# A decoder trunk's opening: the first modulation by width halves, two gate units on the first half of h, idle wide products, and the bias tables moved into the FFN

## The chip, the cores and the metric

The kernel runs on one core of one Trainium2 chip. The metric is the device time of one execution in microseconds. Three runs of the kernel before gave 1429.51, 1430.33 and 1430.44, so its median is 1430.33 us.

## The reference

Two decoder layers over x (256 tokens, width 1024), all in float32. Each layer has three sub-layers, each wrapped in the same way, with shift, scale and gate taken from c by one matrix:

```python
c_act = silu(c)
mod = (c_act @ ada_w[l] + ada_b[l]).reshape(bsz, 3, 3, 1024)      # ada_w[l]: 1024 x 9216
h = rms_norm(x, ln_pre[i]) * (1 + scale) + shift
x = x + res_w * gate * rms_norm(fn(h), ln_post[i])
fn = FFN:    (silu(h @ w_gate) * (h @ w_up)) @ w_down             # 1024 -> 2816 -> 1024
fn = mixing: three attentions (sliding window with sinks and bias, native sparse, stick-breaking),
             merged by gates, then one output projection
```

Only the first sub-layer of layer 0 matters here, the first FFN: nothing of it can start until the shift and scale columns of mod for this sub-layer are known, and those need 1024 rows of ada_w times 2048 columns, 8.4 MB.

## The kernel before, in words

All products run as three products of rounded operands: a float32 operand is split into a high part (rounded, `_hi`) and a low part (the rest, `_lo`), and `three` (L1362 to L1367) adds hi*hi, lo*hi and hi*lo. Weights come in units of 1 MB. A unit is loaded by SP into `w_raw` (three slots, `load`), its high part is made by ACT (`hi_parts`, L583), its low part by DVE (`lo_parts`, L869), and PE uses it from a ring of four slots. Each engine's order is written out by hand in its own block, and semaphores tie them.

The FFN takes its 2816 hidden columns in 11 steps of 256. A step j has three units: GA(j), the gate and up weights for rows 0 to 511 of h; GB(j), the same for rows 512 to 1023; and D(j), the down weights. For each of the two token tiles PE adds GA and GB into one PSUM bank (`gate_up`, 12 products of 128x512 a tile and unit), ACT takes the silu of its gate half (L664), DVE multiplies it by the up half (L991, counted in `act_done`), PE turns the result (`turn`, L1440), ACT and DVE split it (L670, L999), and the down projection adds 12 products a tile into banks 0 to 3 (`down`). GA(j+1) and GB(j+1) come ahead of D(j). Between these DVE also sums rows of ada_w for later gates and shifts (`gate_sum`, L1010 and L1013, in steps 0 and 1; `ada_sum`, L1041 and L1045, from step 2 on).

The opening, which the change rewrites:

- SP loads 16 blocks of 128 rows of ada_w into four buffers (`first_modulation`, L458): eight for the 1024 shift columns, then eight for the 1024 scale columns. A block may be issued when the sum four before it is done. x and the norm tables follow the first four blocks, and units 0, 1 and 2 (GA, GB of step 0, GA of step 1) stand between and behind the rest.
- DVE multiplies each block by its column of c_act and adds it up (`first_sum`, L1165 and L1168). Between the sums it copies the tables that PE turned (L1175 to L1179), inverts and scales x (L901, L906) and makes the low parts of units 0 and 1.
- ACT squares x for its norm (L588, L589), scales half of it (L610), makes the high parts of units 0 and 1, then issues the loads of the bias tables (2 x 1 MB, L760) and of the masks.
- PE turns the scaled x into banks 0 to 3 (`h_columns`, L1393) and reduces the two sums over partitions with a matrix of ones (`first_columns`, L1617, eight products that each appear as two records).
- DVE makes shift and gain (L875 to L882), and DVE and ACT apply them by quarters of the width and round (L913, L617, L626, L921); the first FFN product follows.

## Time and profile before

| | |
|---|---|
| median of three runs | 1430.33 us |
| the profiled execution | 1430.92 us |
| its span | 1429.1 us |
| PE busy | 1355.6 us (95%) |
| DVE busy | 1005.9 us (70%) |
| ACT busy | 695.6 us (49%) |
| DMA | 300.30 MB, 210 GB/s on average |
| first FFN product | at 48.83 us of the span |

The profile lists for each engine when its instructions started and what ended an idle time ahead of them. In the timeline a line gives the start, the time from the first start to the last end, the engine, the line of the kernel, the operation and how many are merged. The engines' starts in the opening are what to read here: the time at which one engine's product is needed by the next.

### The profile page before, as it was taken

What the parts mean: (1) busy time and instruction counts of PE and PEld (TensorE: products, weight loads), DVE (VectorE), ACT (ScalarE), POOL (GpSimd) and SP (SyncE); (2) the same over time, 40 slices, a digit from 0 to 9 for tenths busy, and PEclk for the clock granted to TensorE, in tenths of its full rate; (3) what the DMA queues carried; (4) which work ended last, traced back from release to release, by engine and by line L of the source; (5) the groups of instructions that cost most, each with busy time, mean ns of one, the idle gap of its engine ahead of it and who ended that gap; (6) DMA issues with size and microseconds to landing.
All of it is one profiled execution on the core that took longest, in us unless ns stands there. A gap on an engine that the chain in (4) does not pass through costs nothing.

```text
span 1429.1 us, 18714 instructions
## 1 busy us (share of the span) xinstructions
PE 1355.6 (95%) x7413; PEld 1139.4 (80%) x7413; DVE 1005.9 (70%) x1475; ACT 695.6 (49%) x997; POOL 1.2 (0%) x9
## 2 busy tenths in 40 slices
PE   2799999999999999999999999999999999999998
PEld 1688888998877787888888888899887777788886
DVE  5687886487887657678766787766778766667443
ACT  2533434544666537433455344374455753743342
POOL 0000000000000000000000000000000000000000
PEclk9799999999999999999999999999999999999999
DMA  9998985654444554898827899737334545387550
GB/s 332 320 328 301 306 301 166 185 146 148 133 147 134 185 169 143 301 313 302 300 84 246 309 319 317 251 98 204 133 110 145 174 151 174 100 301 247 177 177 30
DMA packets 209927, 300.30 MB, mean 210 GB/s; under 512 B 11911, under 2 KB 145807, under 8 KB 209840
## 3 DMA queue, kind: packets, MB, share of 16 engines
q1 hardware_dynamic: 206872, 296.49, 62.4%
q10 hardware_dynamic: 2968, 2.62, 0.6%
q8 instruction: 59, 0.97, 0.3%
q14 instruction: 28, 0.23, 0.0%
HBM read 298.00 MB, written 1.07 MB: 209 GB/s over the span
## 4 chain that ended last, share of the span: by engine, by line
PE 67%; DVE 12%; ACT 10%; issue 5%; DMA 3%; SPq 2%; ACTq 0%; DVEq 0%
PE ps L1365 20%; PE ps L1367 20%; PE ps L1366 20%; ACT w_hi L583 4%; DVE w_lo L869 4%; PE ps L1378 2%; DMA arena<-in_ada_w 1%; PE ps L1440 1%; ACT arena L701 1%; DMA w_raw<-in_w_in 1%; SPq L540 1%; PE ps L1760 1%; PE ps L1405 1%; DVE arena L1344 1%; DVE x L953 1%
## 5 line engine op out<-in xcount | busy, mean ns | idle before, releaser
L869 DVE TENSOR_TENSOR w_lo<-w_raw,w_hi 128x2048 fp32r<-128x2048 f32 x204 | 466.4, 2289 | 164.3 <-ACT w_hi L583 164.2
L583 ACT ACTIVATE w_hi<-w_raw 128x2048 fp32r<-128x2048 f32 x204 | 389.5, 1910 | 188.8 <-PE ps L1367 151.3
L1365 PE MATMUL ps<-w_hi,h_hi 128*128 128x512 f32 (+2 forms) x1056 | 405.9, 384 | 9.6 <-DVE h_lo L921 9.6
L1367 PE MATMUL ps<-w_hi,h_lo 128*128 128x512 f32 (+2 forms) x1056 | 398.8, 378 | 0.0
L1366 PE MATMUL ps<-w_lo,h_hi 128*128 128x512 f32 (+2 forms) x1056 | 398.8, 378 | 0.0
L1365 PEld LDWEIGHTS ps<-w_hi,h_hi 128*128 128x128 f32 x1056 | 199.5, 189 | 47.5 <-issue 10.2
L1367 PEld LDWEIGHTS ps<-w_hi,h_lo 128*128 128x128 f32 x1056 | 199.4, 189 | 37.4
L1366 PEld LDWEIGHTS ps<-w_lo,h_hi 128*128 128x128 f32 x1056 | 199.7, 189 | 34.4
L1365 PE MATMUL ps<-w_hi,act_hi 128*128 128x512 f32 x480 | 190.2, 396 | 3.8 <-DVE arena L1124 3.8
L1366 PE MATMUL ps<-w_lo,act_hi 128*128 128x512 f32 x480 | 188.7, 393 | 0.0
L1367 PE MATMUL ps<-w_hi,act_lo 128*128 128x512 f32 x480 | 188.3, 392 | 0.0
L1045 DVE SCALAR_TENSOR_TENSOR arena<-arena,c_act 128x512 f32<-128x512 f32 x182 | 136.3, 749 | 3.7
L1365 PEld LDWEIGHTS ps<-w_hi,act_hi 128*128 128x128 f32 x480 | 91.2, 190 | 23.7 <-issue 4.7
L1367 PEld LDWEIGHTS ps<-w_hi,act_lo 128*128 128x128 f32 x480 | 91.2, 190 | 19.3
L1366 PEld LDWEIGHTS ps<-w_lo,act_hi 128*128 128x128 f32 x480 | 91.3, 190 | 18.6
L670 ACT ACTIVATE act_hi<-ps 128x512 fp32r<-128x512 f32 x44 | 26.3, 597 | 147.6 <-PE ps L1440 147.6
L1365 PE MATMUL ps<-h_hi,w_hi 128*128 128x256 f32 x336 | 96.9, 288 | 0.0
L1366 PE MATMUL ps<-h_lo,w_hi 128*128 128x256 f32 x336 | 95.3, 284 | 0.0
L1367 PE MATMUL ps<-h_hi,w_lo 128*128 128x256 f32 x336 | 95.2, 283 | 0.0
L999 DVE TENSOR_TENSOR act_lo<-ps,act_hi 128x512 fp32r<-128x512 f32 x44 | 30.4, 690 | 82.0 <-ACT act_hi L670 82.0
L664 ACT ACTIVATE arena<-ps 128x256 f32<-128x256 f32 x88 | 33.8, 385 | 110.2 <-PE ps L1367 110.1
L1365 PEld LDWEIGHTS ps<-h_hi,w_hi 128*128 128x128 f32 x336 | 64.7, 193 | 0.3
(201 smaller groups left out, 1293.3 us busy)
## 6 DMA issues: line engine op xcount, KB each, us to landing
arena<-in_ada_w SPq DMA_DIRECT2D x52, 1024.0 KB, 7.4
w_raw<-in_w_in SPq DMA_DIRECT2D x104, 512.0 KB, 4.7
w_raw<-in_ffn_w_gate SPq DMA_DIRECT2D x88, 512.0 KB, 4.0
w_raw<-in_ffn_w_up SPq DMA_DIRECT2D x88, 512.0 KB, 5.1
w_raw<-in_ffn_w_down SPq DMA_DIRECT2D x88, 512.0 KB, 4.5
arena<-in_ada_w SPq DMA_DIRECT2D x40, 512.0 KB, 6.3
w_raw<-in_w_branch SPq DMA_DIRECT2D x24, 512.0 KB, 4.6
w_raw<-in_w_out SPq DMA_DIRECT2D x16, 512.0 KB, 4.2
```

The costliest lines, as they stand in the source:

```text
L540: sp.dma_start(w1[:, e, cs], rows[:, cs]).then_inc(w1_in, 16)
L583: act.activation(w_hi[:, u % RING, :], w_raw[:, u % RAW, :], ACT.Copy).then_inc(hi_ready, 1)
L664: act.activation(ffn_s[:, t, :], ps[:, GU + t, 0:FB], ACT.Silu).then_inc(silu_done, 1)
L670: act.activation(act_hi[:, 0, 2 * (j % 2):2 * (j % 2) + 2, :], ps[:, TB, :].rearrange("p (a b) -> p a b", b=S), ACT.Copy).then_inc(ahi_rea ...
L701: act.activation(job_p[:, b, P:3 * P], job_s[:, b, P:3 * P], ACT.Exp, bias=st[:, 3:4], accum_out=st[:, 5:6]).then_inc(front_done, 1)
L869: dve.tensor_tensor(w_lo[:, u % RING, :], w_raw[:, u % RAW, :], w_hi[:, u % RING, :].bitcast(F32), ALU.subtract).then_inc(lo_ready, 1)
L999: dve.tensor_tensor(act_lo[:, 0, 2 * (j % 2):2 * (j % 2) + 2, :], ps[:, TB, :].rearrange("p (a b) -> p a b", b=S), act_hi[:, 0, 2 * (j % 2 ...
L1045: ins = dve.scalar_tensor_tensor(out=acc, in0=src[:, c], scalar=c_act[:, k:k + 1], in1=acc, op0=ALU.mult, op1=ALU.add)
L1365: pe.matmul(out_, lh, rh, start=first, stop=False, skip_group_check=True)
L1366: pe.matmul(out_, lh, rl, start=False, stop=False, skip_group_check=True)
L1367: return pe.matmul(out_, ll, rh, start=False, stop=last, skip_group_check=True)
L1378: ins = pe.matmul(ps[:, MODB, 256 + i:256 + i + WIDE], src[:, i * P:i * P + P], ones[:, :], start=True, stop=True, skip_group_check=True)
```

## The change

Everything lies in the first sub-layer and ahead of it.

- The 16 blocks of ada_w now hold half of the width each: 512 shift columns and the 512 scale columns that go with them (two runs of 2 KB a row). After eight blocks shift and scale of h's first half are complete. `first_columns` and the new `first_shift_gain` run once for each half, with a PSUM bank each (7 and 6).
- The opening's units 1 and 2 change places: unit 1 is GA of step 1, unit 2 is GB of step 0. SP loads four units, not three, ahead of the gate's rows. PE computes GA(0) and GA(1) for both tiles as soon as h's first half is there, reduces the second half's sum, then does GB(0), GB(1) and D(0). So that two steps can be open at once, step 1's gate and up results go to banks 0 and 2 (`gate_bank`), and D(0), which writes these banks, waits for step 1's products with silu (`act_done`).
- DVE applies shift and gain to tile 0's first half and tile 1's second half, ACT to the others (`by_dve`). All h low parts stay on DVE.
- PE gets eleven products of the identity with x, 128x512 in float32, whose results nothing reads: two ahead of the turning of x, two behind it, two after the first columns, three ahead of the second columns and two after them.
- ACT scales tile 0 of x before it squares tile 1. The loads of the two bias tables move behind FFN steps 4 and 5, those of the masks behind step 6.

```diff
--- before.py
+++ after.py
...
 
         def quarter(l, s, t, q):
 
+            if l == 0 and s == 0:
+                return q // 2 * 4 + t * 2 + q % 2 + 1
             return ((l * NSUB + s) * TOK + t) * 4 + q + 1
+
+        def by_dve(l, s, t, q):
+
+            return (q // 2 == t) if l == 0 and s == 0 else q < 2
...
+        def gate_bank(l, f, j, t):
+
+            return 2 * t if l == 0 and f == 0 and j == 1 else GU + t
...
-        def ffn_unit(q):
-
+        def ffn_unit(q, opening):
+
+            if opening and q in (1, 2):
+                return ("GA", "GB")[q - 1], 2 - q
             if q < 2:
...
 
                 if n >= 4:
                     sp.wait_ge(ada_done, n - 3)
-                b, k = n // KC, n % KC
-                sp.dma_start(ada_raw[:, n % 4, :],
-                             A["ada_w"][0, k * P:k * P + P, b * D:b * D + D]).then_inc(ada_full[n % 4], 16)
+                h, k = n // KC, n % KC
+                sp.dma_start(ada_raw[:, n % 4, :].rearrange("p (b x) -> p b x", b=2),
+                             A["ada_w"][0, k * P:k * P + P, 0:2 * D].rearrange("p (b x) -> p b x", b=2)[:, :, h * HALF:h * HALF + HALF])\
+                    .then_inc(ada_full[n % 4], 16)
...
-            for n in range(4, 8):
+            for n in range(4, 7):
                 first_modulation(n)
             load(0, 0)
-            for n in range(8, 12):
+            for n in range(7, 9):
                 first_modulation(n)
             load(0, 1)
+            for n in range(9, 12):
+                first_modulation(n)
+            load(0, 2)
             for n in range(12, 16):
                 first_modulation(n)
-            load(0, 2)
+            load(0, 3)
             for k in range(4):
                 first_gate(k)
...
-                for q in range(3 if start else 0, FFN_UNITS):
+                for q in range(4 if start else 0, FFN_UNITS):
                     load(l, k0 + q)
...
+            def bias_load(i):
+
+                if i == 0:
+                    act.wait_ge(scratch_out, 16)
+                act.dma_start(bias[:, HEADS * i:HEADS * i + HEADS, :],
+                              bass.AP(tensor=A["scratch"].tensor, offset=i * 8 * 384, ap=[[1, P], [384, 8], [1, 256]])).then_inc(setup_in[2], 16)
...
                 for j in range(FSTEPS - 1):
-                    step(j, max(3 * j, 1), lambda i: hi_parts(l, k0 + 3 * j + AHEAD + i))
+                    step(j, max(3 * j, 1 if opened else 2), lambda i: hi_parts(l, k0 + 3 * j + AHEAD + i))
+                    if not opened and j in (4, 5):
+                        bias_load(j - 4)
+                    if not opened and j == 6:
+                        mask_loads()
...
             for t in range(TOK):
                 rms_of_x(0, 0, t)
-            for t in range(TOK):
                 scale_x(0, 0, t)
             hi_parts(0, 0)
+            act.wait_ge(first_mods, 3)
+            for q in range(2):
+                round_quarter(0, 0, 0, q)
+            for q in range(2):
+                shift_quarter(0, 0, 1, q)
+                round_quarter(0, 0, 1, q)
             hi_parts(0, 1)
-            act.wait_ge(scratch_out, 16)
-            sc = A["scratch"]
-            for i in range(2):
...
+            hi_parts(0, 2)
             act.wait_ge(mod_made, mods_before(0, 0))
-            high_h(0, 0, 0)
-            high_h(0, 0, 1)
-            hi_parts(0, 2)
+            for q in (2, 3):
+                shift_quarter(0, 0, 0, q)
+                round_quarter(0, 0, 0, q)
+            for q in (2, 3):
+                round_quarter(0, 0, 1, q)
             hi_parts(0, 3)
...
-            dve.wait_ge(setup_pe, 2)
-            dve.tensor_copy(vec[0:8, :, 0:384], ps[0:8, 4:6, 0:384]).then_inc(setup_dve, 1)
...
+            def first_shift_gain(h, made):
+
+                cols = ps[:, FIRST_BANK[h], 256:256 + KC]
+                c0 = 4 * h
+                dve.wait_ge(setup_pe, 9 + h)
+                made.counted(dve.tensor_tensor(modc[:, 0, c0:c0 + 4], cols[:, 0:4], adab_t[:, c0:c0 + 4], ALU.add))
+                made.done(dve.tensor_tensor(modc[:, 0, KC + c0:KC + c0 + 4], cols[:, 4:8], adab_t[:, KC + c0:KC + c0 + 4], ALU.add))
+                made.done(dve.scalar_tensor_tensor(out=mod_a[:, 0, c0:c0 + 4], in0=modc[:, 0, KC + c0:KC + c0 + 4], scalar=1.0,
+                                                   in1=ln_t[:, 0, c0:c0 + 4], op0=ALU.add, op1=ALU.mult))
+
+            for n in range(4):
                 first_sum(n)
+            dve.wait_ge(setup_pe, 2)
+            dve.tensor_copy(vec[0:8, :, 0:384], ps[0:8, 4:6, 0:384]).then_inc(setup_dve, 1)
             dve.wait_ge(setup_pe, 8)
...
-            for n in range(8, 10):
-                first_sum(n)
+            dve.wait_ge(setup_dve, 4)
+            first_sum(4)
             for t in range(TOK):
                 invert_x(0, 0, t)
                 scale_high(0, 0, t)
+            first_sum(5)
+            first_sum(6)
             lo_parts(0, 0)
-            for n in range(10, 14):
+            first_sum(7)
+            first_sum(8)
+            first_shift_gain(0, Own(dve, first_mods))
+            for q in range(2):
+                shift_quarter(0, 0, 0, q)
+            for q in range(2):
+                low_quarter(0, 0, 0, q)
+            first_sum(9)
+            for q in range(2):
+                low_quarter(0, 0, 1, q)
+            lo_parts(0, 1)
+            for n in range(10, 16):
                 first_sum(n)
-            lo_parts(0, 1)
-            for n in range(14, 16):
-                first_sum(n)
-            dve.wait_ge(setup_pe, 10)
-            shift(0, 0, 0)
-            gain(0, 0, KC)
-            dve.wait_ge(mod_made, mods_before(0, 0))
+            lo_parts(0, 2)
+            first_shift_gain(1, mods)
+            for q in (2, 3):
+                shift_quarter(0, 0, 1, q)
             for t in range(TOK):
-                for q in range(2):
-                    shift_quarter(0, 0, t, q)
-                for q in range(4):
+                for q in (2, 3):
                     low_quarter(0, 0, t, q)
-            for k in range(2, AHEAD):
-                lo_parts(0, k)
+            lo_parts(0, 3)
...
-                        ins = three(ps[:, GU + t, :], (h_hi[:, kc, ts], h_lo[:, kc, ts]), (wh[:, c], wl[:, c]),
...
                 gate_up(k0, 0, 0, 0, first=True)
-                gate_up(k0 + 1, 1, 0, 0, first=True, between=None if first else lambda: h_columns(l, 2 * f, 1))
-                gate_up(k0, 0, 0, 1, first=True)
-                gate_up(k0 + 1, 1, 0, 1, first=True)
-                for j in range(1, FSTEPS):
+                if first:
+                    gate_up(k0, 0, 0, 1, first=True)
+                    for t in range(TOK):
+                        gate_up(k0 + 1, 0, 1, t, first=True)
+                    pe.wait_ge(first_mods, 3)
+                    idle_products(MODB, 3)
+                    first_columns(1)
+                    idle_products(MODB, 2)
+                    for t in range(TOK):
+                        gate_up(k0 + 2, 1, 0, t, first=True)
+                    gate_up(k0 + 3, 1, 1, 0)
+                    turn(0)
+                    gate_up(k0 + 3, 1, 1, 1)
+                    for t in range(TOK):
+                        pe.wait_ge(act_done, 2 * n + 3 + t)
+                        down(k0 + 4, 0, t)
+                else:
+                    gate_up(k0 + 1, 1, 0, 0, first=True, between=lambda: h_columns(l, 2 * f, 1))
+                    gate_up(k0, 0, 0, 1, first=True)
+                    gate_up(k0 + 1, 1, 0, 1, first=True)
+                for j in range(2 if first else 1, FSTEPS):
                     for t in range(TOK):
                         gate_up(k0 + 3 * j - 1, 0, j, t)
...
+                pe.wait_ge(ada_done, KC * h + KC)
+                for i in range(KC):
+                    ins = pe.matmul(ps[:, FIRST_BANK[h], 256 + i:256 + i + WIDE], ada_acc[:, h * D + i * P:h * D + i * P + P], ones[:, :],
+                                    start=True, stop=True, skip_group_check=True)
                 ins.then_inc(setup_pe, 1)
+
+            def idle_products(bank, n):
+
+                for i in range(n):
+                    pe.matmul(ps[:, bank, :], ident[:, :], x[:, 0, 0:512], start=True, stop=True, skip_group_check=True)
...
+            pe.wait_ge(x_in, 16)
+            pe.wait_ge(setup_dve, 3)
+            idle_products(GU, 2)
             for t in range(TOK):
                 h_columns(0, 0, t)
+            idle_products(GU, 2)
             first_columns(0)
-            first_columns(1)
+            idle_products(GU, 2)
             pe.wait_ge(setup_dve, 4)
```

On DVE, from h's first low parts to the shift and gain that end the sums (`h_lo` is a low part of h, `w_lo` one of a unit, L1168 and L1202 are sums); before:

```order
L869 TENSOR_TENSOR w_lo<-w_raw,w_hi 128x2048 [waits hi_ready]
L1168 SCALAR_TENSOR_TENSOR arena<-arena,c_act 128x1024 [waits ada_done,ada_full2]
L1168 SCALAR_TENSOR_TENSOR arena<-arena,c_act 128x1024 [waits ada_done,ada_full3]
L1168 SCALAR_TENSOR_TENSOR arena<-arena,c_act 128x1024 [waits ada_done,ada_full0]
L1168 SCALAR_TENSOR_TENSOR arena<-arena,c_act 128x1024 [waits ada_done,ada_full1]
L869 TENSOR_TENSOR w_lo<-w_raw,w_hi 128x2048 [waits hi_ready]
L1168 SCALAR_TENSOR_TENSOR arena<-arena,c_act 128x1024 [waits ada_done,ada_full2]
L1168 SCALAR_TENSOR_TENSOR arena<-arena,c_act 128x1024 [waits ada_done,ada_full3]
L875 TENSOR_TENSOR modc<-ps,adab_t 128x8 [waits setup_pe]
```

and now:

```order
L957 TENSOR_TENSOR h_lo<-arena,h_hi 128x2x128 [waits hhi_ready] x2
L905 TENSOR_TENSOR w_lo<-w_raw,w_hi 128x2048 [waits hi_ready]
L1202 SCALAR_TENSOR_TENSOR arena<-arena,c_act 128x1024 [waits ada_done,ada_full2]
L1202 SCALAR_TENSOR_TENSOR arena<-arena,c_act 128x1024 [waits ada_done,ada_full3]
L1202 SCALAR_TENSOR_TENSOR arena<-arena,c_act 128x1024 [waits ada_done,ada_full0]
L1202 SCALAR_TENSOR_TENSOR arena<-arena,c_act 128x1024 [waits ada_done,ada_full1]
L1202 SCALAR_TENSOR_TENSOR arena<-arena,c_act 128x1024 [waits ada_done,ada_full2]
L1202 SCALAR_TENSOR_TENSOR arena<-arena,c_act 128x1024 [waits ada_done,ada_full3]
L905 TENSOR_TENSOR w_lo<-w_raw,w_hi 128x2048 [waits hi_ready]
L1211 TENSOR_TENSOR modc<-ps,adab_t 128x4 [waits setup_pe]
```

The low part of a third unit now stands between the last sum and the shift and gain, and h's first half ahead of the sums.

On PE, at the start of the first down projection (operand `act_hi`); before:

```order
L1366 MATMUL ps<-w_lo,h_hi 128x512
L1367 MATMUL ps<-w_hi,h_lo 128x512
L1365 MATMUL ps<-w_hi,act_hi 128x512 [waits alo_ready,lo_ready]
L1366 MATMUL ps<-w_lo,act_hi 128x512
L1367 MATMUL ps<-w_hi,act_lo 128x512
```

and now:

```order
L1419 MATMUL ps<-w_lo,h_hi 128x512
L1420 MATMUL ps<-w_hi,h_lo 128x512
L1418 MATMUL ps<-w_hi,act_hi 128x512 [waits alo_ready,lo_ready,act_done]
L1419 MATMUL ps<-w_lo,act_hi 128x512
L1420 MATMUL ps<-w_hi,act_lo 128x512
```

The down projection gained the wait for `act_done`.

On PE, between the units on h's first half and those on its second (L1693 are idle products, L1686 the columns), only in the change:

```order
L1420 MATMUL ps<-w_hi,h_lo 128x512
L1693 MATMUL ps<-x,ident 128x512 [waits first_mods]
L1693 MATMUL ps<-x,ident 128x512 x2
L1686 MATMUL ps<-ones,arena 128x64 [waits ada_done]
L1686 MATMUL ps<-ones,arena 128x64 x7
L1693 MATMUL ps<-x,ident 128x512 x2
L1418 MATMUL ps<-w_hi,h_hi 128x512 [waits hlo_ready,lo_ready]
```

The three idle products stand ahead of the wait for the last sum, the two behind it ahead of the wait for h's second half.

## Rows read from the trace of the kernel before

**Rows 1.** The page, busy time of each engine with its share of the span.

```profile
PE 1355.6 (95%) x7413; PEld 1139.4 (80%) x7413; DVE 1005.9 (70%) x1475; ACT 695.6 (49%) x997; POOL 1.2 (0%) x9
```

**Rows 2.** Timeline of PE: start, length, engine, line, what [idle before, releaser].

```profile
4.27 2.72 PE L1608 MATMUL ps<-arena 33*8 33x384 f32 x4 [1.20 <-DVE arena L1155]
...
14.82 0.44 PE L1623 MATMUL ps<-ident,arena 48*128 48x48 f32 x2 [7.83 <-DMA arena<-in_cmp_pos]
...
27.21 3.67 PE L1393 MATMUL ps<-ident,arena 128*128 128x128 f32 x16 [11.16 <-ACT arena L610]
30.67 2.11 PE L1617 MATMUL ps<-ones,arena 128*128 128x64 f32 x16
42.80 3.67 PE L1617 MATMUL ps<-ones,arena 128*128 128x64 f32 x16 [10.02 <-DVE arena L1168]
48.83 0.76 PE L1365 MATMUL ps<-w_hi,h_hi 128*128 128x512 f32 x1 [2.36 <-DVE h_lo L921]
...
54.94 0.43 PE L1367 MATMUL ps<-w_hi,h_lo 128*128 128x512 f32 x1
...
74.08 0.39 PE L1365 MATMUL ps<-w_hi,act_hi 128*128 128x512 f32 x1
```

**Rows 3.** Timeline of DVE from the table copies to step 1's products.

```profile
20.98 0.20 DVE L1175 COPY ln_t<-ps 128x48 f32<-128x48 f32 x1
...
21.43 0.27 DVE L1179 COPY pos_t<-ps 64x128 f32<-64x128 f32 x1
...
29.60 2.29 DVE L869 TENSOR_TENSOR w_lo<-w_raw,w_hi 128x2048 fp32r<-128x2048 f32 x1 [2.08 <-ACT w_hi L583]
31.81 5.44 DVE L1168 SCALAR_TENSOR_TENSOR arena<-arena,c_act 128x1024 f32<-128x1024 f32 x4
...
46.51 0.17 DVE L875 TENSOR_TENSOR modc<-ps,adab_t 128x8 f32<-128x8 f32 x1 [3.77 <-PE ps L1617]
...
63.35 0.42 DVE L991 TENSOR_TENSOR arena<-arena,ps 128x256 f32<-128x256 f32 x1 [1.11 <-ACT arena L664]
...
75.95 0.74 DVE L991 TENSOR_TENSOR arena<-arena,ps 128x256 f32<-128x256 f32 x2
```

**Rows 4.** Timeline of ACT: x's tile 1 squared, x scaled, h rounded.

```profile
16.52 1.04 ACT L588 ACTIVATE arena<-x 128x1024 f32<-128x1024 f32 x1
...
17.68 0.29 ACT L589 ACTIVATE stat<-stat,eps_t 128x1 f32<-128x1 f32 x1
...
26.43 1.34 ACT L610 ACTIVATE arena<-x,stat 128x512 f32<-128x512 f32 x2 [8.46 <-DVE stat L901]
...
47.81 0.42 ACT L626 ACTIVATE h_hi<-arena 128x256 fp32r<-128x256 f32 x1 [15.26 <-DVE arena L913]
...
50.68 0.42 ACT L626 ACTIVATE h_hi<-arena 128x256 fp32r<-128x256 f32 x1
...
55.48 3.71 ACT L583 ACTIVATE w_hi<-w_raw 128x2048 fp32r<-128x2048 f32 x2
```

**Rows 5.** DMA rates over 0 to 24 us, a window of 2, the mixer at 380 to 410.

```profile
GB/s 0 0 7 109 82 167 82 239 382 403 430 423 416 410 423 410 423 437 423 358 289 211 282 314 410 416 423 389 410 403 377 357 355 345 355 394 391 396 416 430
...
34.00:36.00 2.00, 0.00 (x0) 0.00 (x0) 1.79 (x3) 0.00 (x0) 0.00 (x0) 0.63 0.99 280
...
GB/s 0 85 238 399 399 432 421 126 0 0 0 22 68 208 401 399 309 14 0 0 0 0 0 0 22 235 303 396 410 426 290 16 0 0 0 0 8 117 295 407
```

**Rows 6.** The page, DMA queue of ACT: packets, MB, share of 16 engines' span.

```profile
q10 hardware_dynamic: 2968, 2.62, 0.6%
```

**Rows 7.** Windows of opening and step 5 (busy, clock, DMA share, GB/s); DVE waits.

```profile
20.00:30.00 10.00, 2.79 (x13) 2.79 (x14) 5.26 (x12) 3.13 (x3) 0.00 (x0) 1.00 1.07 384
...
137.90:154.70 16.80, 16.80 (x78) 13.91 (x77) 13.53 (x14) 6.91 (x7) 0.00 (x0) 1.00 0.91 313
...
145.37 0.49 DVE L1041 TENSOR_SCALAR arena<-arena,c_act 128x512 f32<-128x512 f32 x1 [0.42 <-DMA arena<-in_ada_w]
...
155.29 0.69 DVE L999 TENSOR_TENSOR act_lo<-ps,act_hi 128x512 fp32r<-128x512 f32 x1 [2.20 <-ACT act_hi L670]
```

More of the change, by code:

```diff
@@ L48 @@
 WIDE = 64
+HALF = D // 2
 ADA_WIDTH = D // 2
@@ L229, in trunk_program @@
         GU, TB, MODB = 4, 6, 7
+        FIRST_BANK = (7, 6)
         QB, MB, SB, MID, OB = 0, 2, 4, 6, 7
@@ L245, in trunk_program @@
         ada_done = sem("ada_done")
+        first_mods = sem("first_mods")
         cols_ps = sem("cols_ps")
@@ L406, in unit_parts @@
             if 0 <= q < FFN_UNITS:
-                kind, j = ffn_unit(q)
+                kind, j = ffn_unit(q, l == 0 and f == 0)
                 if kind == "D":
@@ L663, in step @@
                             act.wait_ge(unit_used, used(l, k0) + end)
-                        act.activation(ffn_s[:, t, :], ps[:, GU + t, 0:FB], ACT.Silu).then_inc(silu_done, 1)
+                        act.activation(ffn_s[:, t, :], ps[:, gate_bank(l, f, j, t), 0:FB], ACT.Silu).then_inc(silu_done, 1)
                         if j == 0 and t == 0 and opened:
@@ L1426, in gate_up @@
                             wait_h(l, 2 * f, kc, t)
-                        ins = three(ps[:, GU + t, :], (h_hi[:, kc, ts], h_lo[:, kc, ts]), (wh[:, c], wl[:, c]),
+                        ins = three(ps[:, gate_bank(l, f, j, t), :], (h_hi[:, kc, ts], h_lo[:, kc, ts]), (wh[:, c], wl[:, c]),
                                     kc == 0, kc == KC - 1)
@@ L1610, in _, with first_columns @@
             ins.then_inc(setup_pe, 1)
-            def first_columns(b):
-                pe.wait_ge(ada_done, KC * b + KC)
-                for c in range(KC):
-                    i = b * KC + c
-                    ins = pe.matmul(ps[:, MODB, 256 + i:256 + i + WIDE], ada_acc[:, i * P:i * P + P], ones[:, :], start=True, stop=True,
-                                    skip_group_check=True)
+            def first_columns(h):
+                pe.wait_ge(ada_done, KC * h + KC)
+                for i in range(KC):
+                    ins = pe.matmul(ps[:, FIRST_BANK[h], 256 + i:256 + i + WIDE], ada_acc[:, h * D + i * P:h * D + i * P + P], ones[:, :],
+                                    start=True, stop=True, skip_group_check=True)
                 ins.then_inc(setup_pe, 1)
+            def idle_products(bank, n):
+                for i in range(n):
+                    pe.matmul(ps[:, bank, :], ident[:, :], x[:, 0, 0:512], start=True, stop=True, skip_group_check=True)
             pe.wait_ge(setup_in[0], 64)
```

32 lines of the change are left out of this document (15 added, 17 removed).

## The prediction

> **What bounds the kernel now.** I read the page first: PE is busy 95% of the span [rows 1], and the list of waits holds no wait of PE between 62 and 230 us. The whole kernel after the opening is therefore one PE chain, and a change of the opening is worth what it moves the point from which PE never waits again. I take as that point D, the first product of the first down projection, at 74.08 us [rows 2]. Then I read the opening engine by engine in the timeline. PE transposes the norm tables at 14.82, the normalised x at 27.21, reduces the two column sums at 30.67 and 42.80, and starts the FFN at 48.83. The reader should see the start-to-start times there: 16 column products take 2.11 us at 30.67 and 3.67 us at 42.80, the same work at 2.4 and at 1.2 GHz; PE had stood idle for 10 us between. The FFN itself runs at 0.43 us a product until about 55.1, and at 0.23 after [rows 2]. DVE sets the pace ahead of that: sums, low parts, then shift and gain at 46.51 [rows 3].
>
> All sums are against the profiled execution: 1430.92 us, its span 1429.1. The median of the runs is 1430.33, 0.59 lower, and I apply the difference to the median.
>
> **The change, step by step.** Call T1 and T2 the starts of the shift and gain for h's first and second half on DVE. Before, there is only one such moment, 46.51.
>
> Up to T1. The norm tables are still turned at 14.82, because the DMAs ahead of them are the same; they are done at about 16.1. The copies take 0.72 (20.98 to 21.70) and end near 16.9; sum 4 ends at 18.2 (four sums take 5.44, so 1.34 each, the last to its end 1.3) [rows 3]. The statistics of x now alternate with its scaling on ACT, so tile 1's square starts only after tile 0 is scaled: 18.3 + 0.1 + 0.65 (two scalings take 1.34), then 1.45 to its root (16.52 to 17.97) [rows 4], 20.5. Inverting and DVE's own half of the scaling take about as long as ACT's half, 0.6: DVE goes on at 21.1, a stall of about 1.7 that was not there before. Sums 5 and 6: 23.8. Low part 0 (2.2 from start to next start, 29.60 to 31.81): 26.0. Sums 7 and 8: 27.3, then 28.1. PE's first columns start at 27.4: 2.1 us at full clock, 3.7 at half [rows 2]. PE's two idle products end near 24, so the clock may have fallen; I take half, T1 = 31.2 (full: 29.7).
>
> T1 to T2. Rounding starts T1 + 1.3, and the six ACT steps (round, round, shift, round, shift, round) take 3.3 (47.81 to 51.10); the high part takes 1.9 [rows 4]. So low part 1 starts at T1 + 6.6 and ends at + 8.8; the two h low parts and sum 9 fit in that wait. Six sums are 8.0, low part 2 2.2: T2 = T1 + 19.0 = 50.2. The second columns (2.1) lie under low part 2. T2 is 3.7 later than 46.51: DVE does more ahead of it (low part 2, h's first half, the stall on the root), and that is the first price.
>
> The sums need their rows in time. Each row of ada_w is now two runs of 2 KB and not one of 4 KB. The first DMAs reach 410 to 437 GB/s with 4 KB rows; the mixer's transfers, with runs of 1 and 2 KB, reach 426 to 432 [rows 5], so I charge nothing; the lower bound of rates that I saw with mixed queues, 280 [rows 5], came with the bias tables, which are gone from here. A transfer is issued when the sum four before it is done, so in a row of sums it has 4.0 us, of which the bytes take 1.25 at 420 GB/s: I take that as enough. The Trainium skill ("DMA: Bandwidth & Descriptors", Measured) gives 341 GB/s for a 1 MB transfer alone and less for smaller ones; by it the sixteen transfers (8.39 MB) would take 24.6 us, an estimate, about 4.6 longer than at 422, and the time would be some 4 us higher. The rows of queued transfers speak against it.
>
> T2 to D. ACT: shift and round twice and two roundings, done at T2 + 3.8; high part 3 + 1.9 (two take 3.71) [rows 4]; low part 3: T2 + 8.0. The two products with silu: T2 + 8.8. PE's second half of step 0 starts at about T2 + 2 and is done by then; unit 3 (two times 2.7, and the turn 0.6) ends at T2 + 14. But D now also waits for step 1's products, because step 1's gate and up results stand in banks 0 and 2, which the down projection overwrites. On DVE these come after four gate sums, three low parts and one act_lo: 63.77, the end of the pair at 63.35, to 75.95 [rows 3], 12.2 us. So D = T2 + 8.8 + 12.2 + 0.5 = T2 + 21.5 = 71.7, against 74.08: **-2.4**. PE stands idle for 7.5 us before D. This is what I expect to take most of the gain.
>
> Restart. After 11 and after 10 us of idle the rows show the low clock, so I take D to start at 1.2 GHz. Bounds: 0, if it does not fall; 2.9, the FFN's start (48.83 to 55.1 at half); nearest is the transposes' restart, half from 27.21 to about 30.7, 3.5 us, of which half is lost [rows 2]: **+1.75**.
>
> Idle products. A product of 384 columns took 1.3 us with the clock low (two in 2.7, L1608) [rows 2], so one of 512 some 1.7, or 0.85 at full clock. The first six lie in waits for x and for sums 4 to 8 or beside DVE's shift; the three and two around the second columns lie beside sums 10 to 15 and after the columns, where h's quarters take 1.9 us. Cost 0 with the clock up. With that cover gone they cost what rival 2 says.
>
> Bias tables and masks, 2.62 MB on ACT's queue, 0.6% of the span in DMA time, so 8.6 us [rows 6], move into steps 4 to 6. A step of 16.8 us has DMA share 0.91, and 1.07 where it is saturated, so a step has 2.7 us of room; DVE waits 2.20 there for act_hi and 0.42 for ada_w [rows 7]. A table delays the SP queue by up to 4 us, about what this idle time and PE's distance cover. I charge 0; bounds 0 and +4. Issuing the six masks in step 6 holds ACT some 3.5 us ahead of one silu; the product that needs it comes over 3 us later. 0. The DMA time removed from the opening is worth nothing in itself, as DVE, not DMA, is the limit from T1 to T2.
>
> Sum: -2.4 + 1.75 = -0.65. Of 1430.92 that leaves 1430.3; of the median 1429.7.
>
> **Rivals.**
> 1. The clock stays up (nearly) everywhere: T1 at 29.7, so D 1.5 earlier, and no loss at D. -3.9: 1426.4. For it: the idle products are placed for it. Against: nothing runs on PE in the 7.5 us before D. The Trainium skill ("TensorE: Matmul & The Clock Gate", What's actually happening) has the clock low by default and released by activity; by that rule the idle products can help at T1 and cannot at D.
> 2. The other side, PE late in the opening: columns at half clock until 31.1, two idle products at 1.7 each until 34.5, 48 products of step 0 and 1 (10.9, and 1.75 more while the clock is low) until 47.2, three idle products 2.6, 49.8, columns 2.1: T2 = 51.9 and not 50.2, and with the idle products at half clock too 54. D shifts by as much: +1.1 to +3.2 in all, 1431.4 to 1433.5. It decides once PE ends step 1's first units later than about 45.5. For it: the clock was low at 27.21 and at 42.80, after 11 and 10 us of idle [rows 2], and here PE idles 3 us before the first columns. Against: at the FFN's start the clock did rise under such products, and the ones here come with 4 us to spare if it is up from the start.
> 3. The tables in steps 4 to 6 stop DVE, and through it PE: +1 to +4 over the sum, 1430.7 to 1433.7. It decides where SP's backlog passes DVE's idle 2.6 us of a step plus PE's distance. For it: DVE already waits for ada_w there. The Trainium skill ("DMA: Bandwidth & Descriptors", Rules for kernel authors) says that another issuing engine adds no bandwidth; by that rule, which the 280 GB/s beside the tables bear out, they do take SP's share. Against: the backlog has six more steps to drain.
>
> **Numbers.** Likeliest 1429.7 (chance 0.58); rival 1 0.20; rival 2 0.12; rival 3 0.10. One measurement tells about 0.2%, 2.9 us, from no change. Faster than 1427.5: rival 1 and the favourable edge of the likeliest, 0.25. Slower than 1433.2: the far ends of rivals 2 and 3, 0.12. Range: from rival 1 to the upper middle of 2 and 3, 1426.3 to 1432.8.
>
> **What would show it.** Right: T2 near 50, FFN products from about 35, one PE idle of 7 to 8 us ahead of the down projection released by DVE's product with silu, 0.43 us products for 3 to 6 us after it, D near 71.7, no PE wait from there on. Wrong: a T2 under 47 or D under 69 (gain of several us), the clock at full right after the gap, the columns of the second half waiting for PE's idle products, or PE waits between 100 and 200 us.

## The result, and the profile after

The changed kernel takes 1434.75 us (median of 11 runs, 1432.58 to 1436.38), the kernel before, beside it, 1429.99 (11 runs, 1428.10 to 1433.29). The ratio of the two is 1.0031, with a 95% interval of 1.0022 to 1.0039: slower, where 1429.7 was forecast with a range up to 1432.8. The change was measured a second time, with other runs of before beside it: 1.0017 (1.0002 to 1.0032). By means the two distances are 4.2 (plus or minus 1.2) and 2.5 (1.8) us, and 3.6 (1.0) with each weighted by its certainty. The loss of 3.6 us is the number to explain. The profiled execution took 1434.23 us, its span is 1432.4.

PE's timeline of the opening, changed kernel (L1697 turns the norm tables, L1686 makes the columns, L1418 to L1420 are the FFN's products; in brackets the idle time before the row and who ended it):

```profile
14.52 0.44 PE L1697 MATMUL ps<-ident,arena 48*128 48x48 f32 x2 [7.57 <-DMA arena<-in_cmp_pos]
...
26.78 2.66 PE L1686 MATMUL ps<-ones,arena 128*128 128x64 f32 x16 [2.92 <-DVE arena L1202]
...
38.24 0.50 PE L1418 MATMUL ps<-w_hi,h_hi 128*128 128x512 f32 x1 [0.56 <-DVE w_lo L905]
...
47.98 2.00 PE L1686 MATMUL ps<-ones,arena 128*128 128x64 f32 x16 [1.42 <-DVE arena L1202]
...
71.62 0.79 PE L1418 MATMUL ps<-w_hi,act_hi 128*128 128x512 f32 x1 [7.61 <-DVE arena L1027]
```

And DVE's (L1211 is the first operation of shift and gain, L1202 a sum, L1027 the product with silu):

```profile
20.05 0.16 DVE L937 RECIPROCAL stat<-stat 128x1 f32<-128x1 f32 x1 [1.63 <-ACT stat L608]
...
29.47 0.16 DVE L1211 TENSOR_TENSOR modc<-ps,adab_t 128x4 f32<-128x4 f32 x1 [2.09 <-PE ps L1686]
...
46.64 1.28 DVE L1202 SCALAR_TENSOR_TENSOR arena<-arena,c_act 128x1024 f32<-128x1024 f32 x1 [1.70 <-DMA arena<-in_ada_w]
...
50.04 0.16 DVE L1211 TENSOR_TENSOR modc<-ps,adab_t 128x4 f32<-128x4 f32 x1
...
71.15 0.75 DVE L1027 TENSOR_TENSOR arena<-arena,ps 128x256 f32<-128x256 f32 x2
```

Against [rows 2, 3] the structure is the forecast one: a stall of 1.63 us on the root, T1 at 29.47 (forecast 31.2), T2 at 50.04 (forecast 50.2), D at 71.62 (forecast 71.7) after 7.61 us of idle that DVE's product with silu ended. That T2 and D stand where they were forecast is luck: T1 was 1.7 us early, and the way from T1 to T2 was 1.6 us too long. Read by itself this trace has the change 0.4 us ahead at 230 us, and it still ends 3.3 us behind. Two things had to be found: whether this execution is a typical one, and what happens behind 230 us.

For the second, the windows of PE (start and end, length, PE busy with its instructions, granted clock, DMA share, GB/s) show the clock at the boundary (the end of a sub-layer) behind the mixer, in the changed kernel:

```profile
525.00:527.00 2.00, 2.00 (x14) 0.82 0.99 336
527.00:529.00 2.00, 2.00 (x6) 0.50 0.46 163
529.00:531.00 2.00, 2.00 (x8) 0.83 0.70 188
```

PE is busy all the time and still at 1.2 GHz for 3.4 us. The kernel before shows the same boundary at full clock (first line), but has such a stretch where its first FFN ends:

```profile
525.00:527.00 2.00, 2.00 (x18) 1.00 0.57 135
...
234.00:236.00 2.00, 2.00 (x17) 0.98 1.07 378
236.00:239.00 3.00, 3.00 (x8) 0.50 0.12 38
239.00:242.00 3.00, 3.00 (x14) 0.94 0.00 0
```

What stands ahead of it is the same at each boundary, sixteen products that lay the gate over the partitions (L1405), each over 8 rows of PE only:

```profile
233.88 2.05 PE L1405 MATMUL ps<-gt,ident 8*128 8x128 f32 x16
235.85 0.77 PE L1365 MATMUL ps<-w_hi,act_hi 128*128 128x512 f32 x1
236.42 0.63 PE L1366 MATMUL ps<-w_lo,act_hi 128*128 128x512 f32 x1
```

Behind 230 us and ahead of the last few microseconds the profiled execution of before has 13.6 us of half clock, that of the changed kernel 17.1. The places differ: 236, 727 and 1041 us in the one, 236, 526, 728 and 929 in the other.

### The profile page after: what moved, and what is told of

It is laid out like the page before. It is cut to its first block, busy times and chain, and to the rows that moved or that the text cites. A ratio compares the mean times of both kernels' runs of the same rounds, so it can differ in the third digit from the quotient of the medians.

```text
span 1432.4 us, 18764 instructions
## 1 busy us (share of the span) xinstructions
PE 1367.8 (95%) x7435; PEld 1142.3 (80%) x7435; DVE 1005.5 (70%) x1478; ACT 694.9 (49%) x997; POOL 1.2 (0%) x9
## 4 chain that ended last, share of the span: by engine, by line
PE 66%; DVE 13%; ACT 11%; issue 6%; SPq 2%; DMA 2%; ACTq 0%; DVEq 0%
PE ps L1418 20%; PE ps L1420 20%; PE ps L1419 20%; ACT w_hi L602 4%; DVE w_lo L905 4%; PE ps L1431 2%; ACT arena L740 1%; PE ps L1493 1%; SPq L559 1%; PE ps L1838 1%; PE ps L1458 1%; DMA w_raw<-in_w_in 1%; DVE arena L1397 1%; DVE x L989 1%; DVE arena L949 1%
## 5 line engine op out<-in xcount | busy, mean ns | idle before, releaser
L1418 PE MATMUL ps<-w_hi,h_hi 128*128 128x512 f32 (+2 forms) x1056 | 405.8, 384 | 8.4 <-DVE h_lo L957 7.8
L1420 PE MATMUL ps<-w_hi,h_lo 128*128 128x512 f32 (+2 forms) x1056 | 398.5, 377 | 0.0
L1418 PEld LDWEIGHTS ps<-w_hi,h_hi 128*128 128x128 f32 x1056 | 199.1, 189 | 47.5 <-issue 9.4
L1420 PEld LDWEIGHTS ps<-w_hi,h_lo 128*128 128x128 f32 x1056 | 199.1, 189 | 37.5
L1418 PE MATMUL ps<-w_hi,act_hi 128*128 128x512 f32 x480 | 191.6, 399 | 11.4 <-DVE arena L1027 7.6
L1420 PE MATMUL ps<-w_hi,act_lo 128*128 128x512 f32 x480 | 189.9, 396 | 0.0
L1418 PEld LDWEIGHTS ps<-w_hi,act_hi 128*128 128x128 f32 x480 | 92.1, 192 | 31.9 <-DVE arena L1027 8.0
L1420 PEld LDWEIGHTS ps<-w_hi,act_lo 128*128 128x128 f32 x480 | 91.8, 191 | 19.6
L1418 PE MATMUL ps<-h_hi,w_hi 128*128 128x256 f32 x336 | 96.5, 287 | 0.0
L1420 PE MATMUL ps<-h_hi,w_lo 128*128 128x256 f32 x336 | 95.0, 283 | 0.0
L1418 PEld LDWEIGHTS ps<-h_hi,w_hi 128*128 128x128 f32 x336 | 64.4, 192 | 0.3
```

The source lines that it names most:

```text
L1418: pe.matmul(out_, lh, rh, start=first, stop=False, skip_group_check=True)
L1420: return pe.matmul(out_, ll, rh, start=False, stop=last, skip_group_check=True)
```

## Experiments

Ratios are to runs of the kernel before on the same chip. Where the text says "gate point", it is the start of the row of sixteen gate products at the end of the first FFN, 233.88 in the trace of before and 233.49 in that of the changed kernel.

**Which part of the change.** The tables back in the opening:

```diff
             hi_parts(0, 0)
+            for i in range(2):
+                bias_load(i)
+            mask_loads()
             act.wait_ge(first_mods, 3)
```


> The changed kernel with the two bias loads and six mask loads issued in the opening again (on ACT's queue, after high part 0). Where the 4.8 us went: the trace of the changed kernel has the opening 0.4 us ahead of the kernel before at 121 and at 230 us, and 3.3 us behind at the end, so the loss lies behind 230 us. Theory A (the loss is clock: in that run the granted clock fell to 0.5 after the boundaries at 527 and 930 us and not at 1042): tables make no difference, 1433 to 1436. Theory B (the late tables disturb steps 4 to 6 and what follows): back near the kernel before, 1429 to 1431, with 0.4 to 3 us more in the opening if the tables take DMA time from the first rows of ada_w. Against B: no wait of PE between 100 and 200 us.

1436.02 us, 1.0032 (1.0020 to 1.0044): as the changed kernel. Undoing the move gains nothing. In its trace T1 to T2 takes 22.7 us, against 20.2 to 20.6 in six traces without the tables there, and D comes at 75.42. So in the opening the tables do hold up DVE; why the whole time does not show it stays open.

Without the eleven idle products (the calls of `idle_products` taken out):


> The changed kernel without its eleven idle products. Theory A: the idle products matter only to the clock before 32 us, where PE is not what is waited for, except at the first columns (2.66 us with them): 0 to +1.5 us on T1 (29.5 to 31), and so 1434 to 1437. Theory C (the idle products draw on what the clock gate grants later in the program): the half-clock stretches behind 500 us go, 1430 to 1432.

1435.01 us, 1.0023 (1.0010 to 1.0035). They cost nothing that can be told in the time, and they win nothing that can be told there. The trace has D at 75.05, behind a stretch of low clock from 51.5 to 58.3 us, where the changed kernel has 71.62 and, in a second trace below, 73.00. The falls behind 230 us stay (239, 331, 734, 932).

The kernel before with the tables alone moved into steps 4 to 6:


> The kernel before with only the bias and mask loads moved to steps 4 to 6 of the first FFN. Theory A: no difference, 1428 to 1433 like the kernel before, opening at most 0.5 us earlier. Theory B: the loss of the change comes with this part alone, 1434 to 1436.

1429.99 us, 0.9996 (0.9985 to 1.0008). With the first run this settles the tables for the time: no gain, no loss, and rival 3 falls as the cause. In the traces they are not quite free. In this one, and in the one without idle products (second line), PE waits for DVE's product with silu at the last step of the first FFN, while DVE's waits for rows of ada_w between 195 and 234 us add up to 4.3 us (0.9 in the kernel before):

```profile
229.89 0.66 PE L1449 MATMUL ps<-ident,arena 128*128 128x128 f32 x4 [0.35 <-DVE arena L1000]
```
```profile
233.71 0.66 PE L1493 MATMUL ps<-ident,arena 128*128 128x128 f32 x4 [0.86 <-DVE arena L1027]
```

From D to the gate point these two are about 1 us longer than their clock explains; the other traces with late tables are not.

The first four gate sums moved out of DVE's way:

```diff
-                        if j < ADA_FIRST and l == 0 and f == 0:
-                            gate_sum(4 * j + pair)
+                        if j == 1 and l == 0 and f == 0:
+                            gate_sum(2 * pair)
+                            gate_sum(2 * pair + 1)
```


> The changed kernel with the first four gate sums of DVE (5.4 us) moved from step 0 to step 1, behind the product with silu that releases the first down projection. If D, the first product of that projection, is worth one for one what it moves: D from 71.6 to 66 or 67 and the end 4 to 6 us earlier, 1429 to 1431, unless DVE, which then has eight sums in step 1 (10.7 us), makes PE wait in step 2: then 1432 to 1434. If the time does not follow D at all (the end is set by something behind 230 us), 1434 to 1436.

1438.39 us, 1.0047 (1.0029 to 1.0065), rather worse than the changed kernel. D does come earlier, by 3.8 us (5 were expected) against the mean of the four traces with a T1 as late as here, and a new wait takes it back:

```profile
69.40 0.79 PE L1419 MATMUL ps<-w_hi,act_hi 128*128 128x512 f32 x1 [4.47 <-DVE arena L1027]
96.63 0.47 PE L1419 MATMUL ps<-w_hi,h_hi 128*128 128x512 f32 x1 [2.52 <-DVE arena L1027]
```

DVE holds eight sums in step 1 and is late with step 2's product with silu; PE idles 2.52 us there, and the clock falls once more, at 98 us. The gate point is at 235.94.

**The boundaries.** Gate products spread over the projection that follows (in the FFNs; in the mixer one behind each group; only the call in the FFN is shown):

```diff
-                gate_rows_out(l, 2 * f)
-                down(k0 + FFN_UNITS - 1, FSTEPS - 1, 0)
+                down(k0 + FFN_UNITS - 1, FSTEPS - 1, 0, lambda c0, n: gate_rows_out(l, 2 * f, c0, n))
```


> The kernel before, with the sixteen 8-row gate products of each boundary (2.05 us in one row, L1405) spread over the twelve products of the down or output projection that follows (two behind each group of three in an FFN, one in the mixer). Nothing else moves. Theory P (the clock theory): in every trace so far the granted clock falls to 0.5 for 3.4 or 6.8 us after the gate products of some boundaries, with PE busy all the time, and which boundaries varies from run to run; each 3.4 us costs 1.7. Spread, PE's work stays dense and those falls go: 1.7 to 3.4 us at each of three to five boundaries, so 5 to 8 us less than the kernel before, and a narrower spread of the runs. If the falls have another cause: the same time as before within 1 us, and the same number of half-clock stretches.

> The changed kernel with the gate products spread in the same way. Theory P says that the changed kernel meets more of the falls behind 230 us than the kernel before, because its opening ends at another point against them: then this kernel is 7 to 11 us faster than the changed one and within 2 us of the spread version of before, the rest being the opening. Rival (Q): the loss lies in the opening itself, whose first down projection starts 1 to 3 us later in most runs than in the one profiled: then this one is 3 to 5 us slower than the spread version of before, as the changed kernel is against before.

1446.80 us (1.0112) and 1451.64 us (1.0137). The falls at 236 and 930 are gone, as said, and the time is far worse, which was not. What DVE waits for at the end of the first FFN tells it, in the spread version and then in the kernel before (us, times, longest):

```profile
DVE arena L925 <- PE ps L1406: 7.5, 1, 7.5
```
```profile
DVE arena L925 <- PE ps L1405: 3.5, 1, 3.5
```

DVE takes the gate from PSUM before anything else at a boundary. It comes 4 us later here. The other boundaries were not read one by one; the same at four of them would be the 16 us that were lost, which is argued and not shown.

A pure shift of what follows, two products of 512 columns in the chain of step 2:

```diff
                     turn(j - 1)
+                    if first and j == 2:
+                        for i in range(2):
+                            pe.matmul(ps[:, MODB, :], ident[:, :], x[:, 0, 0:512], start=True, stop=True, skip_group_check=True)
```


> The kernel before with two products of 512 columns (0.85 us each at full clock, into a bank that nobody reads) in PE's chain ahead of step 2's second half: a pure shift of everything behind 90 us by 1.7 us. One for one: +1.7 us. Theory P: the shift changes which boundaries see the clock fall, so that the time moves by anything from -1 to +5, and not by 1.7 except by accident.

> The changed kernel with the same two products at the same place. One for one: +1.7 us on the changed kernel, so 1.0043 times before. Theory P: another change than in the kernel before, between -3 and +3 us.

1433.11 us, 1.0017 (1.0003 to 1.0031), and 1435.26 us, 1.0034 (1.0022 to 1.0046). With these intervals the first can be the 1.7 us one for one, and the second can be that or nothing. This does not tell the two theories apart.

Gate products in place, but over 128 rows:

```diff
-        gt = sb("gt", [KC, P])
+        gt = sb("gt", [P, P])
...
+            pool.memset(gt[:, :], 0.0)
...
-                dve.tensor_copy(gt[:, :], ps[0:KC, MODB, 384:512]).then_inc(gt_ready, 1)
+                dve.tensor_copy(gt[0:KC, :], ps[0:KC, MODB, 384:512]).then_inc(gt_ready, 1)
...
-                                    ident[0:KC, c:c + 1].to_broadcast([KC, P]), gt[:, :], start=True, stop=True)
+                                    ident[:, c:c + 1].to_broadcast([P, P]), gt[:, :], start=True, stop=True)
```


> The spread products took the half-clock stretches away from the boundaries (none at 236 nor at 930, where the kernel before and the changed one have them), but DVE got its gate rows later and both kernels lost some 16 us, so nothing followed for the time. Here nothing is moved: in the kernel before the gate products contract over 128 rows and not over 8 (rows 8 to 127 of gt are set to zero once, at the start), same number, same columns, same place. Theory P (the clock falls where PE's array is nearly empty for two microseconds; with 8 rows of 128 a gate product counts as nearly nothing): the falls after the boundaries go, each 3.4 us of half clock is worth 1.7, so 3 to 7 us less than before, 1424 to 1427, and the mean clock goes to 0.99 or more in most runs. Rival: the falls come from the columns or the transposes beside them, and stay: 1429 to 1432.

> The changed kernel with the same gate products over 128 rows. Theory P: with the falls behind 230 us gone, what is left between the changed kernel and the one before is the opening: this one lies within 0 to 2 us of the 128-row version of before, 1425 to 1428 (7 to 10 us less than the changed kernel). Rival Q (the loss is in the opening): 4 to 5 us above the 128-row version of before.

1426.57 us, 0.9966 (0.9953 to 0.9979), and 1427.40 us, 0.9975 (0.9961 to 0.9988). Both kernels gain: by means they lie 6.2 and 4.4 us under the kernel before. PE at the gate point of before with 128 rows:

```profile
233.31 2.00 PE L1406 MATMUL ps<-gt,ident 128*128 128x128 f32 x16
235.07 0.48 PE L1366 MATMUL ps<-w_hi,act_hi 128*128 128x512 f32 x1
235.38 0.40 PE L1367 MATMUL ps<-w_lo,act_hi 128*128 128x512 f32 x1
```

The gate products last as long as over 8 rows, and the product behind them takes 0.40 us and not 0.63: the clock has not fallen. None of the eight traces with 128 rows (these two and six of the runs below) has half clock right behind the gate products of the first four boundaries, 32 in all. In the ten traces that have them over 8 rows in one row, 29 of 40 do.

**The restart at D.** Eight idle products in PE's wait, and both together:

```diff
                     gate_up(k0 + 3, 1, 1, 1)
+                    idle_products(MODB, 8)
```


> The changed kernel with eight more products of 512 columns into an idle bank, right ahead of the first down projection, where PE waits 7.6 us for DVE (8 x 0.85 = 6.8 us at full clock). The half-clock stretch of 6.8 to 10.2 us that every trace of the changed kernel shows around that product goes, and with it some 2.3 us: 1432 to 1433. If the idle products end after DVE, up to 1 us less gain. If what is gained here is given back by more falls behind 230 us: 1434 to 1436.

> The changed kernel with both: gate products over 128 rows and eight idle products ahead of the first down projection. If the two are worth what each is worth alone: 2.3 us below the changed kernel with 128 rows, 1423 to 1426, and the mean clock above 0.993 in most runs.

1431.43 us, 0.9998 (0.9984 to 1.0011), and 1424.27 us, 0.9953 (0.9940 to 0.9967). The first is the kernel before again: with the gate products left over 8 rows, filling the one wait ahead of D takes the whole loss back (the interval lies clear of the changed kernel's first, 1.0022 to 1.0039, and overlaps its second, 1.0002 to 1.0032). PE with the idle products (the helper is L1694):

```profile
64.69 7.03 PE L1694 MATMUL ps<-x,ident 128*128 128x512 f32 x16
72.46 0.50 PE L1418 MATMUL ps<-w_hi,act_hi 128*128 128x512 f32 x1 [0.75 <-DVE arena L1027]
72.80 0.40 PE L1419 MATMUL ps<-w_lo,act_hi 128*128 128x512 f32 x1
```

At this point four kernels were measured again against the same runs of before:


> The changed kernel once more, on the chip and in the rounds of the next three, so that all four stand against the same runs of the kernel before. If its loss is what it was: 1.0022 to 1.0039 times before. Its trace is a second look at the opening: D (the first product of the first down projection) between 71.6 and 73.5 after 7.6 us of idle, half clock there for 6.8 or 10.2 us, and three to five half-clock stretches behind 230 us.

> The kernel before with gate products over 128 rows, again: the first time only six runs of it could be compared (0.9966, interval 0.9953 to 0.9979). Expected 0.996 to 0.997.

> The changed kernel with gate products over 128 rows, again (first 0.9975, interval 0.9961 to 0.9988). Theory P: its distance to the 128-row version of before is the opening alone, 0.5 to 2 us, clearly less than the 4 to 5 us between the changed kernel and the one before. Rival Q (the loss is in the opening): 4 to 5 us here too.

> The changed kernel with 128 rows and eight idle products ahead of the first down projection, again (first 0.9953). Theory P: below the 128-row version of the changed kernel by the restart alone, 2 to 3 us, and below the 128-row version of before by 1 to 2 us.

The changed kernel 1434.75 us, 1.0017 (1.0002 to 1.0032); 128 rows in before 1424.63, 0.9953 (0.9938 to 0.9967); in the changed kernel 1427.68, 0.9971 (0.9960 to 0.9983); both edits 1424.14, 0.9953 (0.9934 to 0.9971). The two versions with 128 rows stand 1.8 and 3.0 us apart in the two sets, weighted 2.4 (plus or minus 1.2). Theory P had said 0.5 to 2 and its rival Q 4 to 5: Q is outside, and P's upper half is inside, so these runs alone do not refute P. But P also put nearly all of the loss at the boundaries, and idle products ahead of D, far from them, took it back. So the opening carries a good part of it, and the second trace of the changed kernel shows how the first had misled. Its windows around D, then those with idle products:

```profile
64.00:68.00 4.00, 1.38 (x7) 0.92 0.93 302
68.00:71.00 3.00, 0.00 (x0) 0.50 1.00 372
71.00:74.00 3.00, 1.00 (x2) 0.50 1.08 377
74.00:77.00 3.00, 3.00 (x8) 0.50 1.09 357
77.00:80.00 3.00, 3.00 (x13) 0.89 1.05 388
```
```profile
68.00:71.00 3.00, 3.00 (x8) 1.00 1.01 364
71.00:74.00 3.00, 2.25 (x9) 1.00 1.06 373
74.00:77.00 3.00, 3.00 (x15) 1.00 1.09 369
```

D of the second trace, and on DVE T1, the two sums that wait for their rows, and T2:

```profile
73.00 0.80 PE L1418 MATMUL ps<-w_hi,act_hi 128*128 128x512 f32 x1 [7.62 <-DVE arena L1027]
```
```profile
30.98 0.16 DVE L1211 TENSOR_TENSOR modc<-ps,adab_t 128x4 f32<-128x4 f32 x1 [3.10 <-PE ps L1686]
...
45.48 1.28 DVE L1202 SCALAR_TENSOR_TENSOR arena<-arena,c_act 128x1024 f32<-128x1024 f32 x1 [0.43 <-DMA arena<-in_ada_w]
...
48.03 1.28 DVE L1202 SCALAR_TENSOR_TENSOR arena<-arena,c_act 128x1024 f32<-128x1024 f32 x1 [1.26 <-DMA arena<-in_ada_w]
...
51.44 0.15 DVE L1211 TENSOR_TENSOR modc<-ps,adab_t 128x4 f32<-128x4 f32 x1
```

**Was there clock to win in the opening of before?** The kernel before with 128 rows and idle products ahead of its second columns (in the second kernel two more behind them; a wait for `setup_dve` ahead of the first columns is not shown):

```diff
             first_columns(0)
+            for i in range(9):
+                pe.matmul(ps[:, GU + 1, :], ident[:, :], x[:, 0, 0:512], start=True, stop=True, skip_group_check=True)
             first_columns(1)
```


> The kernel before with gate products over 128 rows (that alone: 1423.1 to 1426.9, mean 1425.3 of 12 runs), and nine idle products of 512 columns behind the first eight column products, in PE's wait of 9 to 10 us ahead of the second eight. What the changed kernel should have kept: the opening of before with the clock up. PE's second columns take 2.0 and not 3.67 us, the FFN starts 1.7 us earlier and at full clock. If D, the first product of the first down projection, follows: D at 71.5 to 72 instead of 73.3, and 1423 to 1424; more (1421) if the restart of the FFN at half clock also lies on the path, nothing if DVE sets D anyway (1425.3). If the idle products run at half clock (9 x 1.7 = 15.3 us) they end 5 us late and the time is 1428 to 1430.

> The same with two more idle products between the second columns and the first product of the FFN, where PE waits 2.4 us. The clock stays up through that wait too: at most 1 us less than with nine alone, 1422 to 1424; or the same, if the clock stays up over 2.4 us anyway.

1425.00 us, 0.9942 (0.9928 to 0.9956), and 1426.29 us, 0.9947 (0.9935 to 0.9960), means 1425.3 and 1425.6 of six and five runs. D in the first comes at:

```profile
33.59 9.22 PE L1635 MATMUL ps<-x,ident 128*128 128x512 f32 x18
...
71.93 0.39 PE L1366 MATMUL ps<-w_hi,act_hi 128*128 128x512 f32 x1
```

That is 1.4 us ahead of the mean of before (72.58 in the second kernel, 0.7 ahead). In the time it is within the noise: 128 rows alone had 0.9966 and 0.9953.

## Why the prediction was wrong

**The bounding chain.** That PE never waits between D and 230 us held in the profiled execution; in two other traces it waited 0.35 and 0.86 us at the last step. "The change is worth what it moves D" did not by itself: at which clock PE starts from D, which the sum had as the restart, and the clock behind that come on top. From D to the gate point the kernel before takes 159.8 us (159.75 and 159.74 with 128 rows). The changed kernel takes 161.9 (162.1 in its second trace, 161.9 and 162.0 with 128 rows), and with idle products ahead of D 160.0, 159.9 and 159.9. So the restart costs 2.1 to 2.3 in these four traces, and idle products remove it whole.

**The restart term was put at 1.75 and measures 2.1.** Right in mechanism. A stretch at half clock lasts on into the time after D, so that 4.1 to 4.9 us behind D ran at half clock in the six traces, more than the 3.5 of the row that I took. That the idle time stood ahead of D was forecast and was 7.6 us, for the reason given.

**The move of D was the term that failed: -2.4 was forecast, -0.6 is what the traces have.** It came from both sides. D in six traces with the opening of before: 74.08, 73.16, 73.08, 72.92, 73.56, 73.07, mean 73.3. The profiled execution that all sums were made against is the latest of the six, 0.8 us behind their mean. D in six traces with the changed opening and nothing ahead of D: 71.62, 72.12, 72.71, 73.37, 73.00, 73.57, mean 72.7. The profiled one is the earliest. So "0.4 us ahead at 230 us" is a comparison of a late execution of one kernel with an early one of the other. Of the 1.8 us that the move fell short, 0.8 is the baseline and 1.0 the changed kernel: T1 came 0.9 early, T1 to T2 took 1.5 too long, T2 to D 0.4.

**T1** was put at 31.2 and came at 29.2 to 31.0, by how much of the columns ran at 1.2 and how much at 2.4 GHz; both cases were named. (The forecast's two sums that end at 27.3 and 28.1 should read 27.3 and 28.6; T1 does not hang on it.) **T2 - T1** was put at 19.0 and is 20.2 to 20.6 in all six traces: 20.57 in the first, 20.46 in the second. The missing 1.5 is the waits for rows of ada_w, 1.70 in one and 0.43 + 1.26 in the other, which I charged nothing because "in a row of sums a transfer has 4.0 us". The last block took 5.5 to 5.9 us from issue to landing in all six traces; unit 3's 1 MB is issued right behind it and shares the DMA engines. The Trainium skill ("DMA: Bandwidth & Descriptors", Measured) would have put some 4.6 us there, an estimate. The waits are a third of it, so it had the direction and my rows had not. But the loss is not one of rate over all sixteen transfers: from 38 to 40 us of the first trace the DMA share was 0.03, as the next block waited for a buffer, and the wait came at the last blocks alone. **T2 to D** was put at 21.5 and is 21.5 to 21.6 in three traces, 22.2 to 22.4 in the three where the clock fell near T2.

**Idle products and tables at 0** held in the time (the runs without them and with the tables alone), not in every trace, as said there. The stall on the root (1.63 for 1.7) and the idle time ahead of D (7.6 for 7.5) are as forecast too. None of the signs that I had named for a failure came, and the time still lay outside: they all looked at the opening of a single trace, and none at the clock behind it or at how far the two traces were typical.

**The account.** At the gate point the forecast was -0.65. The traces give -0.6 for D and +2.1 for the restart: +1.5. The end is later by 3.6 (1.0). With 128 rows the gate points are 235.25 and 235.58 against 233.31 and 232.81, 2.4 apart, and so are the ends by means, 2.4 (1.2): no loss behind the gate point is left there that can be told. Over 8 rows some 2 us are left, and their cause stays open. In the first pair of traces 3.7 us are lost behind the gate point. Half clock (17.1 against 13.6 us) gives at most 1.7 of that; PE's waits there add up to 33.2 us against 31.5, another 1.7. But this pair is not typical here either. Two other traces of the opening of before (with late tables, with two more products) had 27 and 24 us of half clock in that part; the second trace of the changed kernel had 24, and three close to it (tables back, no idle products, two more products) 17.1 each. From gate point to end the three traces took 1195.2, 1201.5 and 1200.9 us, the five with the changed opening 1197.7 to 1200.1. So no loss behind the gate point shows in them. The profiled execution lies above the median of its kernel's runs in 15 of 20 cases, so the traces do not exclude one either. The difference of the two distances, 3.6 and 2.4, is 1.2 with an uncertainty of 1.6.

**The rivals.** Rival 1 (clock up everywhere) named what the idle products could and could not do, rightly; it needed them ahead of D, and there they are worth 2.1 to 2.3 in the traces. Rival 2 (PE late in the opening) did not come: the second columns wait for DVE, not behind PE. Rival 3 fell with the tables: its mechanism shows in two traces, for about 1 us, and not in the time. The result lay outside all of them, since none had D move little and restart dear, nor half clock outside the opening, although the trace of before had it at 236.

## What to carry to other kernels

Where a change is worth under 1%, make the sum against several traces or the spread of an event over them: one execution's D was 0.8 us late by itself, a third of the forecast gain. Price a wait of PE by its length and by the clock behind it, and fill it with idle products if the data can't come sooner: here that was worth 2.1 to 2.3 us in the traces. And read the granted clock along the whole span, also where PE is busy all the time.

## What the hardware showed unexpectedly

PE can be busy without a gap and lose its clock. Sixteen products over 8 rows (2.05 us) were followed by 3.4 or 6.8 us at 1.2 GHz at many boundaries, at full clock at others, in the same kernel and with the same instructions. Over 128 rows, zeros in 120 of them, they take the same 2 us, and no fall follows them in eight traces; falls at other places of the mixer remain. The Trainium skill ("TensorE: Matmul & The Clock Gate", What's actually happening) says that activity releases the throttle; here a busy engine was not always an active one. That edit alone took 6.9 us (plus or minus 0.9) off the kernel before, twice what the change under study cost. With the idle products ahead of D it takes the changed kernel to 1424.3 and 1424.1 us, 0.9953 both times, ahead of both kernels; the kernel before with 128 rows alone (0.9966 and 0.9953) is not told apart from it.
